# A decoder step on eight cores: two pairs of adaLN rows multiplied and added on VectorE instead of TensorE

**Profiler page.** How to read it: one execution, slowest core, us unless ns; L and a number is a source line. 1 busy time by engine, 2 the same in 40 slices (tenths; PEclk the granted TensorE clock), 3 DMA queues, 4 the chain that set the end, 5 groups by cost and what they waited for, 6 DMA issues and landing times.

```text
span 272.2 us, 5258 instructions; the slowest of 8 cores (269.9 to 272.2 us)
## 1 busy us (share of the span) xinstructions
PE 249.7 (92%) x2281; PEld 236.8 (87%) x2281; DVE 101.2 (37%) x223; ACT 46.4 (17%) x130; POOL 23.2 (9%) x48
## 2 busy tenths in 40 slices
PE   0559999899999999999999989999999999999990
PEld 0349989799999979899799989999999999999990
DVE  0550202015499688694500113214443604221003
ACT  4210101051157312011300113111110000013001
POOL 1000000000560004621000000000000000003001
PEclk9986989998898999898998999888888999999998
DMA  7999999999999999999999999999999999997002
GB/s 173 310 341 325 356 337 341 334 348 337 346 335 342 331 324 335 338 347 338 347 338 344 343 337 340 338 326 314 354 326 350 329 347 348 336 341 232 7 0 79
DMA packets 13215, 83.79 MB, mean 308 GB/s; under 512 B 1928, under 2 KB 2952, under 8 KB 3336
## 3 DMA queue, kind: packets, MB, share of 16 engines
q1 hardware_dynamic: 13192, 83.46, 91.0%
HBM read 82.58 MB, written 0.87 MB: 307 GB/s over the span
## 4 chain that ended last, share of the span: by engine, by line
PE 66%; DMA 28%; SPq 2%; DVE 1%; ACT 1%; DVEq 0%; issue 0%
DMA ring<-in_weights 28%; PE psum L577 22%; PE psum L344 19%; PE psum L379 9%; PE psum L484 6%; PE psum L543 4%; PE psum L358 2%; SPq L279 2%; PE psum L323 1%; PE psum L445 1%; PE psum L458 1%; DVEq L148 0%; DVE inv L825 0%; SPq L273 0%; PE psum L363 0%
## 5 line engine op out<-in xcount | busy, mean ns | idle before, releaser
L577 PEld LDWEIGHTS psum<-wide,ring 128*128 128x128 f32 x512 | 58.6, 192 | 0.4 <-issue 0.4
L577 PE MATMUL psum<-wide,ring 128*128 128x132 f32 x512 | 59.0, 278 | 0.0
L379 PE MATMUL psum<-early,ring 128*128 128x132 f32 (+2 forms) x256 | 39.3, 315 | 1.3 <-ACT early L860 1.3
L379 PEld LDWEIGHTS psum<-early,ring 128*128 128x128 f32 x256 | 36.4, 208 | 4.0 <-DMA ring<-in_weights 1.7
L344 PE MATMUL psum<-pair,ring 128*128 128x132 f32 x256 | 34.8, 309 | 0.0
L344 PEld LDWEIGHTS psum<-pair,ring 128*128 128x128 f32 x256 | 34.7, 223 | 0.0
L642 DVE SCALAR_TENSOR_TENSOR early<-ring,c_pad,early 128x512 f32<-128x512 f32 (+1 forms) x28 | 27.8, 1034 | 16.8 <-DMA ring<-in_weights 16.8
L543 PE MATMUL psum<-pair,ring 128*128 128x132 f32 x256 | 31.6, 287 | 1.4 <-DMA ring<-in_weights 0.7
L543 PEld LDWEIGHTS psum<-pair,ring 128*128 128x128 f32 x256 | 30.9, 199 | 2.1 <-DMA ring<-in_weights 1.9
L653 DVE TENSOR_TENSOR mod<-psum,small 128x8 f32<-128x8 f32 x8 | 1.3, 164 | 57.6 <-PE psum L363 57.6
L344 PE MATMUL psum<-early,ring 128*128 128x132 f32 x160 | 21.7, 301 | 0.4 <-DMA ring<-in_weights 0.4
(11 more groups left out here) (154 smaller groups left out, 189.7 us busy)
## 6 DMA issues: line engine op xcount, KB each, us to landing
ring<-in_weights SPq DMA_DIRECT2D x77, 1024.0 KB, 33.4
xT<-in_x SPq DMA_DIRECT2D x2, 520.0 KB, 5.7
table<-in_table SPq DMA_DIRECT2D x1, 640.0 KB, 33.5
out_y<-x SPq DMA_DIRECT2D x2, 198.0 KB, 2.2
out_y<-x SPq DMA_DIRECT2D x1, 132.0 KB, 1.9
small<-in_small SPq DMA_DIRECT2D x1, 115.0 KB, 2.5
out_u<-ub SPq DMA_DIRECT2D x1, 68.0 KB
out_k<-kT SPq DMA_DIRECT2D x1, 64.0 KB
```

What stands on the lines that cost most here:

```text
L379: last = mm(psum[:, bank, cols], w[:, j, kk, :], hT[:, k, FROM[name[0]]:NX], start=k == 0 and cols.start == 0, stop=k == DK - 1, skip_grou ...
L577: last = mm(to[:, 0:NQ], w[:, k, :], hid[:, f, :], start=f == 0, stop=f == FK - 1)
```

**Starting point.**

| | before |
|---|---|
| time, median of 3 runs | 276.06 us (274.98 to 277.26) |
| the profiled execution, its own time | 273.97 us |
| its span on the slowest core (core 3) | 272.2 us |
| spans of the eight cores | 269.9 to 272.2 us |
| mean granted TensorE clock, by core | 0.917 to 0.931 |
| TensorE busy | 249.7 us, 92% |
| VectorE busy | 101.2 us, 37% |
| ScalarE busy | 46.4 us, 17% |
| DMA, mean over the span | 308 GB/s, 83.79 MB |
| chain that ended last | PE 66%, DMA 28% |

**Computes.**

```python
mod = (silu(c) @ w_ada + b_ada)[:, None, :]          # c: one row for the prompt, one per sample
sh1, sc1, gt1, sh2, sc2, gt2 = jnp.split(mod, 6, axis=-1)
h = rms_norm(x, g1) * (1 + sc1) + sh1
u, q, k, v, ga, gb = jnp.split(h @ w_in, IN_SPLITS, axis=-1)
a, new_pool = pool_mix(u, ...)                       # windows 2, 4, 8, 16
o = attn_fn(q, k, v, sinks)                          # window of 128, 8 heads on 2 key heads
merged = sigmoid(ga) * (a @ w_a) + sigmoid(gb) * (o @ w_b)
x = x + gt1 * (merged @ w_out)
h2 = rms_norm(x, g2) * (1 + sc2) + sh2
x = x + gt2 * (square(relu(h2 @ w_up)) @ w_down)     # 1024 -> 4096 -> 1024
y = rms_norm(x, final_g)
```

**Patch.**

`sweep` and `sum_rows` take a number `nth`, so that VectorE multiplies and adds pairs 6 and 7 as well as pair 4; their products alternate between two stretches of `early`. TensorE's `pair_rows` for pairs 6 and 7 go; in their place, after the third tile of `up_first(1, 1)` and of `up_first(2, 1)`, it sums the products over the partitions, and turns the row after the sixth tile instead of the third. VectorE sweeps pair 6 ahead of making shift and gain of it, and pair 7 after the h2 tiles of pair 6. In the list of blocks `up_first(0, 0)` and `up_first(2, 0)` each change places with the first block of the pair next to them. The 16 tiles of the up projection that are summed in PSUM stay as they are.

```diff
-BLOCKS += [("pair", PAIRS + 2, 0), ("up_first", 0, 0), ("up_first", 0, 1), ("up_first", 1, 0), ("pair", PAIRS + 2, 1), ("up_first", 1, 1)]
-BLOCKS += [("up_first", 2, 0), ("pair", PAIRS + 3, 0), ("pair", PAIRS + 3, 1), ("up_first", 2, 1), ("up_first", 3, 0), ("up_first", 3, 1)]
+BLOCKS += [("up_first", 0, 0), ("pair", PAIRS + 2, 0), ("up_first", 0, 1), ("up_first", 1, 0), ("pair", PAIRS + 2, 1), ("up_first", 1, 1)]
+BLOCKS += [("pair", PAIRS + 3, 0), ("up_first", 2, 0), ("pair", PAIRS + 3, 1), ("up_first", 2, 1), ("up_first", 3, 0), ("up_first", 3, 1)]
...
+SWEPT_PAIRS = (PAIRS, PAIRS + 2, PAIRS + 3)
...
-    if name[0:2] == ("pair", PAIRS):
-        return "pair_swept", 2 * SWEPT_TILES["pair"] * (name[2] + 1)
+    if name[0] == "pair" and name[1] in SWEPT_PAIRS:
+        return "pair_swept", 2 * DK * SWEPT_PAIRS.index(name[1]) + 2 * SWEPT_TILES["pair"] * (name[2] + 1)
...
-            def sum_rows(kind):
+            def sum_rows(kind, nth=0):
 
-                pe.wait_ge(swept[kind], 2 * DK)
+                pe.wait_ge(swept[kind], 2 * DK * (nth + 1))
...
             def pair_rows(q, halves=range(2)):
 
-                if pair_bank(q) != 3:
-                    pe.wait_ge(root2_done, 1)
-                elif q >= 1:
+                if q >= 1:
                     pe.wait_ge(pair_done, q)
...
             pair_rows(PAIRS + 1, (1,))
-            pair_rows(PAIRS + 2, (0,))
             pair_turn(PAIRS + 1)
...
                     if h == 1 and j == 2 and p in (1, 2):
+                        if p == 1:
+                            pe.wait_ge(root2_done, 1)
+                        sum_rows("pair", p)
+                    if h == 1 and j == 5 and p in (1, 2):
                         pair_turn(PAIRS + p + 1)
 
             for p in range(PAIRS):
-                up_first(p, 0)
-                if p == 1:
-                    pair_rows(PAIRS + 2, (1,))
-                if p == 2:
-                    pair_rows(PAIRS + 3)
-                up_first(p, 1)
+                for h in range(2):
+                    up_first(p, h)
...
             for p in range(PAIRS):
+                if p >= 2:
+                    sweep("pair", range(2 * DK), p - 1)
                 tiles = pair_modulation(PAIRS + p) if p else slice(0, 2)
```

More of the change, by code:

```diff
@@ L183, in decoder_step @@
         products = {kind: t[:, 0:2 * D].rearrange("p (r c) -> p r c", r=2) for kind, t in (("gate1", pair), ("gate2", early))}
-        products["pair"] = early[:, 0:8 * P].rearrange("p (r c) -> p r c", r=2)
+        pair_products = [early[:, 8 * P * i:8 * P * (i + 1)].rearrange("p (r c) -> p r c", r=2) for i in range(2)]
         ones = sb("ones", [P, P])
@@ L226, in decoder_step @@
         up_first_used, up_first_ready = sem("up_first_used"), sem("up_first_ready")
-        swept = {kind: sem(f"{kind}_swept") for kind in products}
+        swept = {kind: sem(f"{kind}_swept") for kind in ("gate1", "gate2", "pair")}
         rows_summed, late_gates = sem("rows_summed"), sem("late_gates")
@@ L315, in free @@
                 return psum[:, m % MAIN, :]
-            def sum_rows(kind):
-                pe.wait_ge(swept[kind], 2 * DK)
+            def sum_rows(kind, nth=0):
+                pe.wait_ge(swept[kind], 2 * DK * (nth + 1))
                 n = P if kind == "pair" else 2 * P
+                product = pair_products[nth % 2] if kind == "pair" else products[kind]
+                bank = pair_bank(SWEPT_PAIRS[nth]) if kind == "pair" else 3
                 for q in range(4):
                     for r in range(2):
-                        last = mm(psum[32 * q:32 * q + 32, 3, 0:n], choose[:, r, :], products[kind][:, r, q * n:(q + 1) * n], start=r == 0, stop=r == 1)
+                        last = mm(psum[32 * q:32 * q + 32, bank, 0:n], choose[:, r, :], product[:, r, q * n:(q + 1) * n], start=r == 0, stop=r == 1)
                 if kind == "pair":
@@ L627, in modulation, with sweep @@
                 tt(mod[:, kind, :, :].rearrange("p (q s) r -> p q s r", s=2), turned, bias.unsqueeze(3).to_broadcast([P, 4, 2, 2]), ALU.add).then_inc(mod_done, 1)
-            def sweep(kind, steps):
-                to = products[kind]
+            def sweep(kind, steps, nth=0):
+                to = pair_products[nth % 2] if kind == "pair" else products[kind]
                 for step in steps:
@@ L634, in sweep @@
                     tiles = SWEPT_TILES[kind]
-                    i = BLOCK_AT[("pair", PAIRS, k // tiles) if kind == "pair" else (kind, k // tiles)]
+                    i = BLOCK_AT[("pair", SWEPT_PAIRS[nth], k // tiles) if kind == "pair" else (kind, k // tiles)]
                     dve.wait_ge(slot_in[i % RING], 16 * (i // RING + 1))
@@ L640, in sweep @@
                     else:
-                        dve.wait_ge(swept[kind], step - 1)
+                        dve.wait_ge(swept[kind], 2 * DK * nth + step - 1)
                         product = stt(to[:, r, :], w, c_pad[:, k, r:r + 1], to[:, r, :], ALU.mult, ALU.add)
```

**Forecast.** Weight transfers bound the kernel until 158.5 us, TensorE from there to the end. Wait 5.5, sum 0.7 and h2 about 0.8 make 7.0 us later; 276.1 + 7.0 - 1.5 (clock) = 281.6 us, range 277.0 to 285.0.

**Effect.** Slower: a run takes 1.8% more time than it did.

| | before | changed |
|---|---|---|
| time, median of 4 executions each, one chip | 276.18 us (274.98 to 277.26) | 280.98 us (280.05 to 281.96) |
| ratio, 95% interval | 1 | 1.0182 (1.0141 to 1.0222) |
| the profiled execution, its own time | 273.97 us | 280.19 us |
| its span, slowest core | 272.2 us (core 3) | 278.4 us (core 2) |
| mean granted TensorE clock, by core | 0.917 to 0.931 | 0.902 to 0.927 |

The kernel is slower by 1.8%. In the later comparisons some cores had a clock of 0.9 or less in many executions; these executions, or where spans are given the dies with such cores, are left out, and what is left is called undisturbed.

A forecast was written before the change was run, and what follows sets the result against it.

The forecast's parts named there:

- TensorE's savings: Ahead of the up_first(2, 1) block: two `pair_rows` leave TensorE, some 4.7 us, of which little is gained.
- VectorE would hold the sum of pair 7: At pair 7's sum: VectorE takes pair 7 up at 153.6 us, after pair 6, and ends at 165.5.
- the wait forecast at 5.5 us: At pair 7's sum: TensorE arrives at 160.0 us and waits for VectorE until 165.5.
- The sum in TensorE's way: After the wait for pair 7's products: TensorE sums them over the partitions, adding 0.7 us.
- 0.8 us for the h2 tiles: After pair 7's transpose: two tiles of matmuls, 1.0 us, cover the 1.8 us to h2, leaving about 0.8.
- the clock would give 1.5 us back after the pause: Over the 35 us behind: clock 0.81 in the profile, a pause ahead may lift it; 1.5 us taken off.
- the 5.5 forecast: Whole kernel: 7.0 us later at pair 7, less 1.5 us through the clock, from 276.1 to 281.6 us.
- nothing behind would absorb the delay: Behind pair 7's sum: TensorE is busy without a break to the end, so the 7.0 us delay stays.

The follow-up runs named there:

- the third: Comparison of the last four experiments on another chip; there the changed kernel, without edit, against the kernel before: 272.8 us against 270.7, ratio 1.0086.

**Why the prediction was right, and where its terms were off.**

The main cause of the slowdown: VectorE's 16 products of pair 7 start only when pair 6 is through (its products, its transposed row and its two h2 tiles), at 153.4 us, and end at 163.5, while TensorE has the block that it works on from 159.5 us. It waits 2.0 to 3.8 us for them, and on seven of eight cores the 12 matmul instructions behind the sum of these products then take 2.5 to 3.0 us in place of 1.6. This was tried on kernels padded with 32 more matmuls behind that place, so that a delay had no wait for a weight block left to vanish in. Padded, the change costs 4.3 us (in spans 4.8). With VectorE's products of pair 7 cut to 16 of 512 columns, all else the same, 2.6 us of 280.0 (in spans 3.2 of 277.2) went away, and the rest came to within 1.7 us of the padded kernel before, which has one undisturbed execution. That the wait is the largest part is shown; the lowered clock behind it is seen in the traces and mostly went with it, but was not changed by itself: the matmuls behind pair 7's sum were slow on five of eight cores of the padded changed kernel and on one of eight with the narrow products.

Point by point:

- That TensorE's savings (the matmuls of pairs 6 and 7, 4.7 us) would mostly be lost, as they lie ahead of a weight block that comes no sooner: right. In the mean of the cores TensorE started on that block 0.9 us earlier than before, and on the slowest core it waited 2.09 us for it instead of 0.84 and started 0.7 us later. No time shows this by itself: with pair 7 alone put back on TensorE the kernel took 1.0021 times before (0.9983 to 1.0060), but with a higher clock than in the result, so that TensorE waited for a weight block again at 233 us, which hides a gain too.
- That VectorE would hold the sum of pair 7: right in its place, too large in its size. The prediction had 0.744 us for each product plus gaps, 11.9 us, and an end at 165.5; they follow one another every 0.66 us, take 10.2 us and end at 163.5. It had TensorE at the sum at 160.0 us (its own row gives 160.3), and TensorE came there at 161.6 on the slowest core, with its block 0.7 us later and 12 slower matmul instructions ahead. So the wait forecast at 5.5 us was 2.0 us on that core and 2.7 to 3.8 on the others.
- The sum in TensorE's way, 0.7 us, and 0.8 us for the h2 tiles: right. The second was 0.78 us, the first 0.67 us at full clock and 1.10 at half.
- That the clock would give 1.5 us back after the pause: this step failed, and its sign was wrong. The other half of the up projection took 34.66 us at 0.81 before and after alike, and right behind the pause the clock was 0.52, so that the sum and 12 matmul instructions took 4.0 us on the slowest core and 2.2 on the one core where the clock was 1.00: 1.8 us lost.
- The two errors cancel, so that the closeness of the number is partly luck. On the slowest core of the changed kernel, before and after: 0.7 us later block, 0.5 in the 12 instructions behind it, 2.0 wait, 1.0 sum, 1.4 in the matmuls behind it, 0.8 wait for h2, together the 6.4 us by which the other half begins later (170.59 and 177.01). Over all cores it is 5.2 us, and in the time 4.8, against the 5.5 forecast. The forecast of 281.6 us thus met 280.98 with a wait that was too long and a clock that was too kind.
- That nothing behind would absorb the delay: right where it was measured, and not elsewhere. In a later comparison, with a granted clock of 0.98, the same kernel was 1.0086 times before (1.0037 to 1.0135), and the other half of the up projection took 29.0 us. In another, with a clock as high, two variants began that half 2.1 us (four products of pair 7 taken up earlier) and 2.6 us (pair 6 put back on TensorE) later than the variant with pair 7 put back; TensorE waited for a block again at 233 us, and they ended no later. With the 32 matmuls more in both kernels, the change cost 4.3 to 4.8 us at the full clock as well.

In the Trainium skill, the page "TensorE: Matmul & The Clock Gate" (Part 1) says that the array's clock is halved by default and released by activity. By that rule a pause costs clock; the trace agrees on seven of eight cores, with 0.52 behind the wait on the slowest, and on the eighth the clock was 1.00 behind a wait of 2.67 us. The same page tells of a current limit that takes a whole die to 13/16 of the clock under dense matmuls on its cores. The 0.81 in the comparison of the result agrees, and stands in stretches on all eight cores; the undisturbed executions on the two chips used later, at 0.96 to 1.00 under the same matmuls on all eight cores, do not.

**What to carry to other kernels.**

Work taken off the busiest engine ahead of a transfer that sets its next start was worth little here, 0.9 of 4.7 us; work put on another engine is paid for where the busiest engine next needs it, so first add up when that engine can begin and end it, in its own order. A pause of TensorE should be priced with slower matmuls behind it, here 1 to 2 us for waits of 2 to 4 us on most cores, and not with time given back. And whether a delay in the middle reaches the end depends on whether the end follows the transfers or TensorE: read for each later stage how far it lags its blocks, and try the change with some extra work there before trusting a "no difference".

**What the hardware showed that was not expected.**

- TensorE's granted clock for the same program differed between the comparisons: mean 0.90 to 0.93 per core in the first, with 0.81 over 35 us of the up projection on its slowest core, and 0.96 to 1.00 in the undisturbed executions of the two others, on two chips. Whether the first was a third chip isn't recorded. The same 256 matmul instructions took 34.83 us on the slowest core of the changed kernel in the first and 28.96 us in the third.
- Of the eight cores of the changed kernel, six waited 3.0 to 3.8 us for VectorE and took 2.5 to 3.0 us for the 12 matmul instructions after the sum, in place of 1.6. A seventh took 2.9 us behind a wait of 2.0, right after another of 2.1 for a block; the eighth took 1.6 behind a wait of 2.7. The length of the wait alone doesn't decide it: in the padded changed kernel 1.6 us followed a wait of 3.0, and 2.5 and 3.0 us followed waits of 1.5, on cores where the instructions ahead had been slow already.
- A VectorE instruction of 0.75 us (512 float32 columns, two tensor inputs) that waits for the one before the last starts every 0.66 us in a row.
